# Experts on 128-slot blocks of routed tokens in a one-core transformer kernel

**Trace summary.** The page is one execution under the profiler, slowest core; times in us unless marked ns, Lnnn a source line. Parts: engine busy times, 40 slices in busy tenths (PEclk is TensorE's granted clock), DMA queues, the critical chain, the costliest instruction groups (busy, mean ns, idle before and its releaser), DMA issues.

```text
span 2469.0 us, 38796 instructions
## 1 busy us (share of the span) xinstructions
PE 2370.0 (96%) x15844; PEld 2089.0 (85%) x15844; DVE 1618.9 (66%) x2251; ACT 1259.5 (51%) x1859; POOL 61.3 (2%) x55
## 2 busy tenths in 40 slices
PE   7999999999999899999999999999989999998999
PEld 7988878888888788888888888798878889887887
DVE  5658677657586776676676676677657755455774
ACT  4535556446356455454444444456656546455652
POOL 0000210000000400000000000000000000000000
PEclk9999999999999999999999999999999999999999
DMA  7424457555233567667667667553436654343664
GB/s 237 134 72 135 139 169 191 187 171 167 70 121 112 177 181 197 187 179 199 187 182 199 194 182 195 171 180 130 146 110 189 193 167 158 112 161 103 175 191 146
DMA packets 477839, 401.04 MB, mean 162 GB/s; under 512 B 21057, under 2 KB 443201, under 8 KB 477553
## 3 DMA queue, kind: packets, MB, share of 16 engines
q1 hardware_dynamic: 475392, 391.32, 52.8%
q0 software_dynamic: 2288, 7.48, 1.0%
HBM read 397.70 MB, written 1.05 MB: 162 GB/s over the span
## 4 chain that ended last, share of the span: by engine, by line
PE 85%; DVE 8%; ACT 4%; issue 2%; DMA 0%; POOL 0%; SPq 0%; DVEq 0%; ACTq 0%
PE bank L1292 22%; PE bank L918 21%; PE bank L1295 11%; PE bank L754 5%; PE bank L1086 4%; PE bank L757 3%; DVE WL L2179 2%; PE bank L1090 2%; PE bank L864 2%; ACT WH L1592 1%; PE bank L846 1%; PE bank L823 1%; PE bank L868 1%; PE bank L816 1%; DVE X L2174 1%
## 5 line engine op out<-in xcount | busy, mean ns | idle before, releaser
L2179 DVE TENSOR_TENSOR WL<-RAW,WH 128x2048 fp32r<-128x2048 f32 (+2 forms) x375 | 849.6, 2267 | 503.7 <-ACT WH L1592 502.0
L1592 ACT ACTIVATE WH<-RAW 128x2048 fp32r<-128x2048 f32 (+2 forms) x375 | 707.3, 1886 | 289.3 <-PE bank L918 257.8
L1292 PE MATMUL bank<-XTB,WH 128*128 128x512 f32 x2336 | 585.0, 392 | 0.0
L1292 PEld LDWEIGHTS bank<-XTB,WH 128*128 128x128 f32 x2336 | 420.5, 189 | 75.6
L1295 PEld LDWEIGHTS bank<-XTB,WL 128*128 128x128 f32 x2336 | 318.7, 190 | 22.8
L1295 PE MATMUL bank<-XTB,WL 128*128 128x256 f32 x2336 | 325.7, 282 | 0.0
L1888 ACT ACTIVATE WK<-bank 128x256 f32<-128x256 f32 x308 | 101.2, 381 | 394.1 <-PE bank L1295 374.4
L2640 DVE TENSOR_TENSOR WK<-bank,WK 128x256 f32<-128x256 f32 x308 | 116.2, 419 | 63.9 <-ACT WK L1888 63.7
L918 PE MATMUL bank<-WL,HIDH 128*128 128x512 f32 x616 | 156.6, 391 | 0.0
L918 PE MATMUL bank<-WH,HIDH 128*128 128x512 f32 x616 | 155.6, 390 | 0.0
L918 PE MATMUL bank<-WH,HIDL 128*128 128x512 f32 x616 | 155.2, 389 | 0.0
(11 more groups left out here) (444 smaller groups left out, 2912.4 us busy)
## 6 DMA issues: line engine op xcount, KB each, us to landing
RAW<-in_exp_w SPq DMA_DIRECT2D x256, 512.0 KB, 4.5
RAW<-in_w_in SPq DMA_DIRECT2D x106, 512.0 KB, 4.7
RAW<-in_ffn_w_gu SPq DMA_DIRECT2D x88, 512.0 KB, 4.9
RAW<-in_ffn_w SPq DMA_DIRECT2D x66, 512.0 KB, 4.3
RAW<-in_ffn_w_down SPq DMA_DIRECT2D x44, 512.0 KB, 4.1
RAW<-in_xa_w_kv SPq DMA_DIRECT2D x32, 512.0 KB, 4.2
RAW<-in_od_w_in SPq DMA_DIRECT2D x24, 512.0 KB, 4.5
RAW<-in_ev_w_in SPq DMA_DIRECT2D x20, 512.0 KB, 4.5
```

The source lines that it names most:

```text
L1292: mm(dst[:, :], wh[:, k, e * P:(e + 1) * P], XTB[:, :, k, :], start=(k == 0), stop=False)
L1592: av(whi(u), raw(u), ACT.Copy).then_inc(sem("wh_ready"), 1)
L2179: v.tensor_tensor(wlo(u), raw(u), whi(u).bitcast(fp32), ALU.subtract).then_inc(sem("wl_ready"), 1)
```

**Timings so far.**

| | us |
|---|---|
| median of 3 runs (2472.28 to 2473.3) | 2472.46 |
| the profiled execution | 2470.74 |
| its span, first to last instruction | 2469.0 |
| PE busy, share of the span | 2370.0, 96% |
| DVE busy | 1618.9, 66% |
| ACT busy | 1259.5, 51% |
| mean DMA rate over the span | 162 GB/s |
| mean granted TensorE clock | 0.991 of full |

**Task.**

```
def swiglu(x, w1, w3, w2):
    return (jax.nn.silu(x @ w1) * (x @ w3)) @ w2

def moe_ffn(x, router_w, router_b, w1, w3, w2):
    logits = (x @ router_w).astype(jnp.float32) + router_b
    top_val, top_idx = lax.top_k(logits, TOP_K)            # 2 of 8
    weights = jax.nn.softmax(top_val, axis=-1)
    combine = jnp.sum(jax.nn.one_hot(top_idx, N_EXPERTS) * weights[..., None], axis=-2)
    y = jnp.zeros_like(x)
    for e in range(N_EXPERTS):
        y = y + combine[..., e:e + 1] * swiglu(x, w1[e], w3[e], w2[e])
    return y
```

**Patch.** The experts no longer work on all 256 tokens. Each token's rank among the tokens of its expert is computed (`ranks`, products with a constant triangle), and for each of 11 blocks a selection matrix of 256 tokens x 128 slots (`selected`, one comparison with a row of 1 to 128). The first eight blocks are the experts' first 128 tokens; three spare blocks take slots 129 to 256 of whichever experts have more than 128, and read their weights at an address that SP loads at run time. They are worked through whether or not they hold a token.

A block gathers its tokens by products with the selection (`gathered`), turns them (`gathered_turned`), and works on 128 columns of slots. In the up units the slots are now stationary and the weights move: 10 units of 4 of the 8 row tiles and 256 columns each of w1 and w3 ("half", rows of 1 KB in HBM), and an eleventh of 128 columns each. Silu and product leave the hidden values with slots on partitions; PE turns them back (`hidden_turned`). The slot's factor is multiplied in there. Six down units multiply one tile of slots. The result is split (`y_high`, `y_low`) and added to the tokens' sums in PSUM by products with the turned selection (`scattered`), during the next block.

In this stage the ring of raw weights has seven places instead of four and that of high parts three instead of two, in memory that `G` does not use there. The router's products now have the tokens stationary and stand, with routing, ranks, the first selection and the first gathering, ahead of the first up unit. The last block's split and scatter stand ahead of the layer norm behind the stage, which has no products beside it any more. Some semaphores of later stages are merged, with the same order. The constants grow by 128 columns.

The diff, cut to its core:

```diff
+EXP_DOWN = [2, 2, 2, 2, 2, 1]
+N_CHUNKS = len(EXP_DOWN)
+N_EUP = 2 * N_CHUNKS - 1
+EXP_UNITS = [("half", 512, 1)] * (N_EUP - 1) + [("cols", 256, 1)] + [("down", kn, 1) for kn in EXP_DOWN]
+assert sum(EXP_DOWN) == ET and len(EXP_UNITS) == 17
...
+SPARE = 3
+assert (SPARE + 1) * (SLOTS + 1) > 2 * S
+NBLK = NEXP + SPARE
+PREP = 5
+STAGES = [("mix0", MIX_UNITS), ("ffn0", FFN_UNITS), ("mix1", MIX_UNITS), ("moe", EXP_UNITS * NBLK),
...
+def ring_place(u, ring, wide):
+    first = U0["moe"]
+    return (u - first) % wide if first <= u < STAGE_END["moe"] else u % ring
+RAW_AT = [ring_place(u, RING, RING + 3) for u in range(len(PLACES))]
+HIGH_AT = [ring_place(u, HALF, HALF + 1) for u in range(len(PLACES))]
...
+            def expert(b, e):
+                u0 = U0["moe"] + len(EXP_UNITS) * b
+                w1, w3 = (a[n][0].rearrange("e (k p) n -> p (e k) n", p=P) for n in ("exp_w1", "exp_w3"))
+                w2 = a["exp_w2"][0].rearrange("e (k p) n -> p (e k) n", p=P)
+                for i in range(N_EUP):
+                    u = u0 + i
+                    free(u)
+                    n = PLACES[u][1] // 2
+                    k0, nk = (4 * (i % 2), 4) if PLACES[u][0] == "half" else (0, KT)
+                    for at, w in ((0, w1), (n, w3)):
+                        put(u, raw(u)[:, :, at:at + n], w[:, bass.ds(e * KT + k0, nk), 256 * (i // 2):256 * (i // 2) + n])
+                for i, kn in enumerate(EXP_DOWN):
+                    u = u0 + N_EUP + i
+                    free(u)
+                    for x in range(2):
+                        if kn == 1:
+                            put(u, raw(u)[:, :, x * 512:(x + 1) * 512], w2[:, bass.ds(e * ET + 2 * i, 1), x * 512:(x + 1) * 512])
+                        else:
+                            put(u, raw(u)[:, x:x + 1, :], w2[:, bass.ds(e * ET + 2 * i + x, 1), :])
...
+                def gathered(b):
+                    pe.wait_ge(sem("sel_ready"), b + 1)
+                    if b:
+                        pe.wait_ge(sem("y_low"), b - 1)
+                    for h in range(2):
+                        for t in range(NT):
+                            for x in (XKH, XKL):
+                                last = mm(bank[6 + h][:, :], SELS[:, b % 2, t, :], x[:, t, h * 512:(h + 1) * 512],
+                                          start=(t == 0 and x is XKH), stop=(t == 1 and x is XKL))
+                        last.then_inc(sem("prep_psum"), 1)
...
+                def up_unit(b, n):
+                    u, c = u0 + len(EXP_UNITS) * b + n, n // 2
+                    k0, nk = (4 * (n % 2), 4) if n < N_EUP - 1 else (0, KT)
+                    if n % 2 == 0 and N_CHUNKS * b + c >= 2:
+                        pe.wait_ge(sem("e_low"), N_CHUNKS * b + c - 1)
+                    if n < 2:
+                        pe.wait_ge(sem("xg_low"), 2 * b + n + 1)
+                    high_in(u)
+                    tokens = slice((b % 2) * P, (b % 2 + 1) * P)
+                    dst = bank[c % 2][:, 0:PLACES[u][1]]
+                    for k in range(nk):
+                        for x in (XTH, XTL):
+                            mm(dst, x[:, k0 + k, tokens], whi(u)[:, k, :], start=(k0 + k == 0 and x is XTH), stop=False)
+                    low_in(u)
+                    for k in range(nk):
+                        last = mm(dst, XTH[:, k0 + k, tokens], wlo(u)[:, k, :], start=False, stop=(k0 + k == KT - 1))
+                    last.then_inc(sem("gemm_done"), 1)
+                def down_unit(b, i):
...
+                    pe.wait_ge(sem("e_low"), N_CHUNKS * b + i + 1)
+                    high_in(u)
+                    kn = EXP_DOWN[i]
+                    for n, (x, w) in enumerate(((EHH, whi(u)), (EHL, whi(u)), (EHH, wlo(u)))):
+                        if n == 2:
+                            low_in(u)
+                        for k in range(kn):
+                            for h in range(2):
+                                last = mm(bank[6 + h][:, :], x[:, 2 * i + k, :], w[:, k, h * 512:(h + 1) * 512],
+                                          start=(i == 0 and k == 0 and n == 0),
+                                          stop=(i == N_CHUNKS - 1 and k == kn - 1 and n == 2))
+                    last.then_inc(sem("gemm_done"), 1)
...
+                def scattered(b):
+                    pe.wait_ge(sem("y_low"), b + 1)
...
+                    for t in range(NT):
+                        for x in (YH, YL):
+                            for h in range(2):
+                                last = mm(bank[2 + 2 * t + h][:, :], SELT[:, b % 2, t * P:(t + 1) * P], x[:, h * 512:(h + 1) * 512],
+                                          start=(b == 0 and x is YH), stop=(b == NBLK - 1 and x is YL), skip_group_check=True)
...
+                router()
+                ranks()
+                gathered(0)
+                gathered_turned(0)
+                for b in range(NBLK):
+                    for n in range(N_EUP):
+                        up_unit(b, n)
+                        if n == 1 and b == 0:
+                            slots(0)
+                        elif n == 1:
+                            scattered(b - 1)
+                        if n in (2, 4, 6, 8, 10):
+                            hidden_turned(b, n // 2 - 1)
+                        if b + 1 < NBLK:
+                            if n == 3:
+                                gathered(b + 1)
+                            if n == 5:
+                                gathered_turned(b + 1)
+                            if n == 9:
+                                slots(b + 1)
+                        if n == 10 and b in (3, 4, 5):
+                            pe.wait_ge(sem("prep_out"), PREP * (b + 2))
+                            if b == 5:
+                                gains()
+                            else:
+                                memory_turned(b - 3)
+                    for i in range(N_CHUNKS):
+                        down_unit(b, i)
+                        if i == 1:
+                            hidden_turned(b, N_CHUNKS - 1)
...
+                def silu_of(b, c):
+                    q = N_CHUNKS * b + c
+                    act.wait_ge(sem("gemm_done"), used_value(u0 + len(EXP_UNITS) * b + min(2 * c + 1, N_EUP - 1)))
+                    if q >= 2:
+                        act.wait_ge(sem("e_made"), q - 1)
+                    w = EXP_DOWN[c] * P
+                    av(ESIL[:, c % 2, 0:w], bank[c % 2][:, 0:w], ACT.Silu).then_inc(sem("e_silu"), 1)
...
+                for b in range(NBLK):
+                    for n in range(len(EXP_UNITS)):
+                        if n == 0 and b:
+                            y_high(b - 1)
+                        if n in (2, 4, 6, 8, 10, 11):
+                            silu_of(b, N_CHUNKS - 1 if n == 11 else n // 2 - 1)
+                        if n in (3, 5, 7, 9, 11, 13):
...
+                        u = u0 + len(EXP_UNITS) * b + n + 2
+                        if u < STAGE_END["moe"]:
+                            split_high(u)
...
+                def selected(b):
+                    if b >= 2:
+                        dve.wait_ge(sem("prep_psum"), PREP * (b - 1))
+                    signal(v.tensor_tensor(SELS[:, b % 2, :, :], iota.unsqueeze(1).to_broadcast([P, NT, SLOTS]),
+                                           VALL[:, :, b:b + 1].to_broadcast([P, NT, SLOTS]), ALU.is_equal), "sel_ready")
...
+                def made(b, c):
...
+                    dve.wait_ge(sem("e_silu"), N_CHUNKS * b + c + 1)
+                    if c == 0:
+                        dve.wait_ge(sem("prep_out"), PREP * (b + 1))
+                    if N_CHUNKS * b + c >= 2:
+                        dve.wait_ge(sem("e_turned"), N_CHUNKS * b + c - 1)
+                    w = EXP_DOWN[c] * P
+                    stt(EH[:, c % 2, 0:w], ESIL[:, c % 2, 0:w], CSLOT[:, b % 2:b % 2 + 1], bank[c % 2][:, w:2 * w],
+                        ALU.mult, ALU.mult).then_inc(sem("e_made"), 1)
...
+                def hidden_low(b, c):
...
+                    m = EXP_DOWN[c]
+                    v.tensor_tensor(EHL[:, 2 * c:2 * c + m, :], bank[c % 2][:, 0:m * P].rearrange("p (m n) -> p m n", m=m),
+                                    EHH[:, 2 * c:2 * c + m, :].bitcast(fp32), ALU.subtract).then_inc(sem("e_low"), 1)
...
+                router()
+                dve.wait_ge(sem("router_psum"), 2)
+                v.tensor_scalar(over, bank[1][:, NT * NEXP:(NT + 1) * NEXP], SLOTS + 0.5, None, ALU.is_gt)
+                step(v.tensor_tensor(VALL[:, :, 0:NEXP], bank[1][:, 0:NT * NEXP].rearrange("p (t e) -> p t e", t=NT), ROUTED, ALU.mult))
+                selected(0)
+                low(u0)
+                combination()
+                gathered_low(0)
+                low(u0 + 1)
+                for b in range(NBLK):
+                    for n in range(len(EXP_UNITS)):
+                        if n == 0 and b:
+                            y_low(b - 1)
+                        if n == 1 and b + 1 < NBLK:
```

(9 more changed lines are left out.)

449 lines of the change are left out of this document (257 added, 192 removed).

**Outcome.** Change in run time: -5.5%.

The kernel with the blocks takes 2338.47 us (median of four runs, 2333.48 to 2341.89), the kernel before in the same comparison 2472.88 (2472.28 to 2474.27): a ratio of 0.945, interval 0.9437 to 0.9463. The forecast was 2344 with a range of 2323 to 2405. The profiled execution of after took 2338.56 us, 2336.8 of them span; before it was 2470.74 us.

A forecast was written before the change was run, and what follows sets the result against it. PE time bounds the expert stage. Start 14.4, blocks 582 and end 24.9 make 621.3 us against 749.3, so -128.0: 2470.74 becomes 2342.7, with the median 1.7 above, 2344; range 2323 to 2405.

The forecast's parts named there:

- The price of the blocks' products: PE's products in a block: 0.228 us per 512 columns, 51.5 us a block, 566.5 for eleven.
- The waits: PE waits in the blocks, allowed because bank reuse had a margin of only 0.5 us: 0.7 us a block, 8 in all.
- Single steps: Extra steps in single blocks: memory tokens' turns, copies and gains 6.3 us; spares' small DVE steps, angles and memory norm 3.
- The cover of the weights: A block's weight loads, 17.3 MB, take 48.5 us and stay 3 us under PE's products, with seven places.
- DVE and ACT: Their work in a block stays under PE's products: DVE 45.6 us, 89% of the block, ACT 39.9.
- The start: Chain ahead of the blocks: first up product near 870, blocks as from 873.0, where the experts began as from 858.6.
- the bound: Ranks ahead of the first block: between ten turns (1.0 us) and ten at the low clock (2.5); 1.0 was taken.
- The end: Behind the blocks: the second tile's turn comes 24.9 us after the last down product.
- Loads pace the blocks: Loads or hand-offs pace part of the blocks: 2386 us at 56 a block, 2429 with all rows at 289; chance 0.24.
- The split hand in hand: DVE's waits for ACT in the weights' split stay: 68.0 us a block, 2518 in all; chance 0.05.
- the 0.58: Granted clock as a share of full in 1595 to 1598 of the trace before, after a gap in PE's work.
- Quicker: Clock stays up at the start, DVE's end chain overlaps better, blocks wait for nothing: 2324 us; chance 0.07.

The follow-up runs named there:

- the light kernel: The kernel with the blocks, with the products of high weights and low tokens left out of the up units: 2302.02 us.
- the realigned kernel: The kernel with the blocks, with the stage's first places in the raw and high rings shifted: 2332.46 us.
- the lightest kernel: The kernel with the blocks, without the low tokens' products in the up units and the low hidden values' products in the down units: 2286.23 us.
- the 23 products: The realigned kernel plus 23 products of 512 columns whose result nobody reads, between the router's products and the first gathering product: 2333.74 us.

**Why the prediction was right, step by step.**

The sum gave 2342.7 for the profiled execution, which took 2338.56: 4.1 too much, by errors that partly cancel: the blocks 11.4 too much, the start 6.1 too little, the end 0.3 too much, and 1.4 more in the later stages, which the sum left as they were. The mechanism held; that the point came this near is in part luck.

*The price of the blocks' products* held: 51.65 against 51.5, +1.6 over eleven. The stationary form, which costs 9.46 a block more, shows that this price was the decisive term.

*The waits*, 0.7 a block by a margin of 0.5 in bank reuse, were mis-sized: outside the single steps below they are 0, which is -8. The low hidden values were rightly named as tight: in the light kernel, where a unit is 0.9 us shorter, PE does wait for them (15.6 us). The larger wait there, for the factor's product (30.4 us), the prediction did not name. And a positive margin costs nothing; I booked a cost on it.

*Single steps*: memory, gains, norm and small DVE steps were put at 6.3 + 3, and measured 1.3 + 2.3 + 2.3 + 0.9 = 6.8: -2.5. The 1.3 came by ACT: its steps for the memory's norm delayed a high part, and DVE stood idle for 4.3 us behind it.

*A double count*: the first block's gather and turns stood both in the start's chain and in the eleven blocks: -2.6. With these four the blocks come to 570.6 (879.1 to 1449.7), where 582 was predicted.

*The cover of the weights* held, and for the stated reason: with seven places no step waits for a load at 337 GB/s. The estimate of 48.5 us a block was near: where PE asks for less, the stream goes at 362 GB/s, 47.8 us for 17.3 MB. What the prediction did not see is how sharp the edge is: with five places the ten distances are 2.2 us longer, and four lose 62 us.

*DVE and ACT*: 44.2 and 38.3 us a block, against 45.6 and 39.9.

*The start* is where it failed: the first up product was to come near 870, with 2.6 us set aside for it at the low clock, so blocks in effect as from 873.0; in truth it came at 879.1, +6.1. The second tile's turn came at 860.25 instead of 856.3, 0.7 from upstream and the rest by the ring places (the realigned kernel has it at 856.5); the prediction took that row from before and never asked which place the stage's first unit would take. The router's products of 8 columns took 0.214 each at the low clock, so that the last ones ended at 867.3 and not 4.1 us behind the tile: +3.0. Ranks and selection took 3.2 against 1.8: +1.4, the upper end of the bound. Gather as predicted, 3.6; turns and copies +0.3. The 2.6 set aside for first up products at the low clock did not come: 0.99 from 879 on. Together 3.95 + 3.0 + 1.4 + 0.3 - 2.6 = 6.1, with 0.1 from rounding.

*The end*: 24.6 against 24.9.

*The rivals.* Loads pace the blocks: not here, but in the kernel with 512 B rows (up to 54.1) and with four places (56.0 to 57.1); its price of 7.7 us a block for all rows at 289 would have needed the down units at that rate too. The split hand in hand: with two high places it does occur, 59.5 us a block, short of the 63.8 at which the gain is gone. With four places, where loads hold PE up, PE was busy for 469 of 500 us and the granted clock was 0.99. The Trainium skill (TensorE: Matmul & The Clock Gate, HAM oscillation) has the clock fall in every tile of a kernel whose PE waits longer for its loads than it works. That did not appear, but no run here has such waits, so none tests it; and the 0.58 that the prediction put beside it stood behind a wait of 3.0 us for DVE, not for a load. Quicker: its third part, blocks that wait for nothing, came true; a clock that stays up is worth 3.4 us in the chain at the start, 0.7 at the end, and nothing that the time can tell.

**What to carry to other kernels.**

When few tokens meet many weights, let the weights move: on 128 slots the same arithmetic took 61.1 us a block with stationary and 51.65 with moving weights. Before adding loads, work out the stream per stage beside PE's time per stage and test the number of places down to where it breaks; here the break lies between four and five, so two of seven places are nearly free for something else. A time that fits a theory is no proof of it: the light kernel's 36 us agreed with a stream limit, while none of its waits was for a load.

**What the runs showed of the hardware.**

- The granted clock was 0.50 (the 1.2 GHz level) from 857 to 879, while PE was busy for 16.75 of 22 us, with products of 8 columns, idle stretches and then eight of 512; it was 0.99 behind those. With 10, 10 and 3 products of 512 columns put between them it was 0.70 and 0.91 in two stretches there (857 to 866, 866 to 874), where after has 0.50 and 0.50, and the gather took 1.96 instead of 3.58 us. With 2, 10 and 3 it was 0.50 and 0.73.
- Products of 8 columns took 0.214 us each at 0.50 (862.06 to 865.49) and 0.111 realigned ahead of the fall (851.82 to 852.71), near the 0.104 of a 128-column turn: their few columns are not what is paid, and what is paid follows the clock.
- In the lightest kernel slices of the stream stood near 350 GB/s with rows of 1 KB and at 396 to 420 with rows of 4 KB; with rows of 512 B, in the kernel that has them, mostly at 273 to 298.
- Where a stage with an own numbering of its places begins, the first unit's place matters: 3.2 us here.
- Stages whose instructions are unchanged differed between kernels: the first token tile's turn ahead of the blocks came at 849.15 in the realigned kernel, 851.68 with the 23 products and 853.85 with stationary weights, and the stretch behind the blocks differed by 2.7 us between the first two. What caused it stays open; it bounds what a trace comparison of two kernels can tell here.
